# Query rotation on VectorE with units of 128 rows, and score maxima in one operation per pair of heads

## The edit

The pairs' rows are laid out as three units of 128 rows (own tokens of head 0, of head 1, and the halo of both). VectorE sums the squares with the mean and epsilon in the same operation, multiplies by the cosines and sines while GpSimd takes the power, adds, and then norms. The query stage gets separate raw slots and split slots for its weights. The factors of the tokens are made beside blocks 0 to 4. In the second layer, bias, negation and minimum with the sink are one operation per pair of heads; the last split of the output goes from GpSimd to ScalarE and VectorE.

```diff
-        held = before.depth if before is not None else 0
+        held = before.raw_depth if before is not None else 0
...
-                sp.wait_ge(before.used, max(...) + 1)
+                sp.wait_ge(before.lo_made if before.apart else before.used, max(...) + 1)
...
-        self.ws = WeightStream(nc, "query_w", keep["ring"], blocks, 6, early=6, gains=gains)
+        self.ws = WeightStream(nc, "query_w", keep["ring"], blocks, 6, early=6, gains=gains, raw_depth=6)
...
+            ctx.enter_context(nc.sbuf_tensor("q_ring_place", [P, ws.raw_depth, PER_BLOCK * BANK], F32))
-            q_rows = sb("q_rows", [P, TRIPLE, 2, SLABW])
+            q_rows = sb("q_rows", [P, TRIPLE, UNITS, QW])
...
-            at(end_of[0] - 4, "diagonal", 0)
-            at(end_of[0] + 1, "spread", 0)
-            at(end_of[0] + 2, "pick", 0)
+            at(0, "diagonal", 0)
+            at(2, "spread", 0)
+            at(4, "pick", 0)
...
-                    at(end_of[s] + 2, "norm", i)
+                    at(end_of[s] + 3, "norm", i)
...
 # GpSimd
                 def root(i):
                     pool.wait_ge(q_summed, i + 1)
-                    for kind_n, (a, b) in enumerate(kinds):
-                        r = r_head[:, i % TRIPLE, kind_n, :, :]
-                        nc.gpsimd.tensor_scalar(r, r, 1.0 / (b - a), EPS, ALU.mult, ALU.add).then_inc(rh_mean, 1)
-                    ...
-                    nc.gpsimd.tensor_tensor(r, r, power[:, 0:8], ALU.pow).then_inc(rh_ready, 1)
-                def rotate(i):
-                    ...                     # three products and a sum for each of two tiles
+                    r = r_head[:, i % TRIPLE, :, :].rearrange("p a b -> p (a b)")
+                    nc.gpsimd.tensor_tensor(r, r, power[:, 0:2 * UNITS], ALU.pow).then_inc(rh_ready, 1)
...
 # TensorE
                 def turn(i):
-                    pe.wait_ge(q_rotated, 2 * i + 2)
-                    pe.wait_ge(n_normed, 2 * i + 2)
+                    pe.wait_ge(q_normed, 2 * i + 2)
...
+                        nc.tensor.transpose(to[:, :, 0:CHUNK], q_rows[:, i % TRIPLE, 2, a:b], ident[:, :])
                         for y in range(2):
-                            for t, first in ((1, 0), (0, CHUNK)):
-                                ...
+                            last = nc.tensor.transpose(to[:, y, CHUNK:LIVE], q_rows[:, i % TRIPLE, y, a:b], ident[:, :])
...
+                        if i == 0:
+                            pe.wait_ge(r_rows_made, 1)
+                            pe.wait_ge(rx_ready, 1)
...
 # ScalarE
-                        for n, rows in tiles:
-                            nc.scalar.activation(q_rows[0:rows, i % TRIPLE, n, :], out[0:rows, n, 0:SLABW], ACT.Copy,
-                                                 scale=r_q[0:rows, n:n + 1]).then_inc(q_copied, 1)
+                        nc.scalar.activation(q_rows[:, i % TRIPLE, 0:2, :], out[:, 0, 0:SLABW].rearrange("p (h c) -> p h c", h=2),
+                                             ACT.Copy, scale=r_q[:, 0:1])
+                        for h in range(2):
+                            last = nc.scalar.activation(q_rows[h * CHUNK:(h + 1) * CHUNK, i % TRIPLE, 2, :],
+                                                        out[0:CHUNK, 1, h * QW:(h + 1) * QW], ACT.Copy, scale=r_q[0:CHUNK, 1:2])
...
 # VectorE
                 def sum_heads(i):
-                    ...                     # 2 tiles x 2 heads x 2 kinds
+                    for unit in range(UNITS):
+                        for kind_n, (a, b) in enumerate(kinds):
+                            part = q_rows[:, i % TRIPLE, unit, a:b]
+                            last = nc.vector.tensor_tensor_reduce(
+                                out=q_squares[:, unit, a:b], in0=part, in1=part, scale=1.0 / (b - a), scalar=EPS,
+                                op0=ALU.mult, op1=ALU.add, accum_out=r_head[:, i % TRIPLE, kind_n, unit:unit + 1])
+                def multiply(i):
+                    ...
+                    q = q_rows[:, i % TRIPLE, :, NOPE:QW]
+                    nc.vector.tensor_tensor(by_cos[:, :, :], q, cos[:, :, :], ALU.mult)
+                    nc.vector.tensor_tensor(by_sin[:, :, 0:HALF], q[:, :, HALF:], sin[:, :, 0:HALF], ALU.mult)
+                    nc.vector.tensor_tensor(by_sin[:, :, HALF:], q[:, :, 0:HALF], sin[:, :, HALF:], ALU.mult)
+                def add(i):
+                    dve.wait_ge(q_products, 3 * i + 3)
+                    nc.vector.tensor_tensor(q_rows[:, i % TRIPLE, :, NOPE:QW], by_cos[:, :, :], by_sin[:, :, :], ALU.add)
                 def norm_heads(i):
+                    add(i)
                     dve.wait_ge(rh_ready, i + 1)
-                    ...                     # 2 kinds x 2 tiles
+                    for kind_n, (a, b) in enumerate(kinds):
+                        ...
+                        part = q_rows[:, i % TRIPLE, :, a:b]
+                        nc.vector.tensor_tensor(part, part, along(r_head[:, i % TRIPLE, kind_n, :], b - a), ALU.mult)
...
 # second layer, VectorE
-                    nc.vector.tensor_tensor(flat(biased[b][:, :, :]), banks[:, SCORE, :], flat(bias[:, b, :, :]), ALU.add)\
-                        .then_inc(s_biased, 1)
-                    nc.vector.tensor_reduce(neg_max[b][:, :], biased[b][:, :, :], AX.X, ALU.max, negate=True)
-                    nc.vector.tensor_tensor(neg_max[b][:, :], neg_max[b][:, :], neg_sink[...], ALU.min).then_inc(maxed, 1)
+                    for m in range(PAIRS):
+                        last = nc.vector.tensor_tensor_reduce(
+                            out=neg_biased[b][:, m, :], in0=banks[:, SCORE, m * P:(m + 1) * P], in1=bias[:, b, m, :], scale=-1.0,
+                            scalar=neg_sink[:, g * PAIRS + m:g * PAIRS + m + 1], op0=ALU.add, op1=ALU.min,
+                            accum_out=neg_max[b][:, m:m + 1])
+                    last.then_inc(maxed, 1)
...
 # second layer, TensorE, before a score
-                        pe.wait_ge(s_biased, u)
+                        pe.wait_ge(maxed, u)
...
 # second layer, last split of the output: ScalarE, then VectorE
+                            nc.scalar.activation(o_hi[:, m * PAIRS:(m + 1) * PAIRS, 0:OWN], o_gated[:, :, :], ACT.Copy)
+                            nc.vector.tensor_tensor(o_lo[:, heads, 0:OWN], o_gated[:, :, :], o_hi[:, heads, 0:OWN].bitcast(F32),
+                                                    ALU.subtract).then_inc(last_split, 1)
```

More of the change, by code:

```diff
@@ L91, in load_early @@
     def load_early(self, sp, before=None):
-        held = before.depth if before is not None else 0
+        held = before.raw_depth if before is not None else 0
         for n in (*range(held, self.early), *range(min(held, self.early))):
             if n < held:
-                sp.wait_ge(before.used, max(m for m in range(len(before.blocks)) if m % held == n) + 1)
+                sp.wait_ge(before.lo_made if before.apart else before.used,
+                           max(m for m in range(len(before.blocks)) if m % held == n) + 1)
             self.start_load(sp, n)
@@ L587 @@
     TRIPLE = 3
+    UNITS = 3
     def __init__(self, nc, io, keep):
@@ L632, in build @@
             cq_hi, cq_lo = sb("cq_hi", [P, KR, LIVE], F32R), sb("cq_lo", [P, KR, LIVE], F32R)
[L633 to L636, removed]
+            q_squares = sb("squares", [P, SUB, LIVE])
+            c_raw = q_squares[:, :, :]
+            r_head = sb("r_head", [P, TRIPLE, 2, UNITS])
+            by_cos, by_sin = (sb(n, [P, UNITS, ROPE]) for n in ("by_cos", "by_sin"))
             banks = ctx.enter_context(nc.psum_tensor("q_banks", [P, 8, BANK], F32))
@@ L708, in _ @@
                 for to, a, b in ((cos[:, :, :], 0, ROPE), (sin[:, :, 0:HALF], HALF, ROPE), (sin[:, :, HALF:], 0, HALF)):
-                    nc.gpsimd.tensor_tensor(to, to, over(rope_gain[:, a:b], P, 2, b - a), ALU.mult).then_inc(tables_made, 1)
+                    nc.gpsimd.tensor_tensor(to, to, over(rope_gain[:, a:b], P, UNITS, b - a), ALU.mult).then_inc(tables_made, 1)
                 pool.wait_ge(tables_made, 3)
@@ L720, in root @@
                     pool.wait_ge(q_summed, i + 1)
-                    for kind_n, (a, b) in enumerate(kinds):
-                        r = r_head[:, i % TRIPLE, kind_n, :, :]
-                        nc.gpsimd.tensor_scalar(r, r, 1.0 / (b - a), EPS, ALU.mult, ALU.add).then_inc(rh_mean, 1)
-                    pool.wait_ge(rh_mean, 2 * i + 2)
-                    r = r_head[:, i % TRIPLE, :, :, :].rearrange("p a b c -> p (a b c)")
-                    nc.gpsimd.tensor_tensor(r, r, power[:, 0:8], ALU.pow).then_inc(rh_ready, 1)
-                def rotate(i):
[L729 to L732, removed]
-                    for n, rows in tiles:
[L734 to L745, removed]
-                for i in range(PAIRS_A):
[L747 to L751, removed]
+                    r = r_head[:, i % TRIPLE, :, :].rearrange("p a b -> p (a b)")
```

(62 more changed lines are left out.)

45 lines of the change are left out of this document (25 added, 20 removed).

## The program it belongs to

```python
def mla_layer(x, ...):
    h = rmsnorm(x, norm_g)
    c_q, c_kv, k_r, gate = split(h @ w_in)              # 512, 512, 64, 2048 columns
    q = (rmsnorm(c_q, q_norm_g) @ w_uq).reshape(B, S, 16, 128 + 64)
    q_n = rmsnorm(q[..., :128], qn_g)                    # per head
    q_r = rope(rmsnorm(q[..., 128:], qr_g), cos, sin)    # per head
    ...
    return x + (attention(q, k, v) * silu(gate)) @ w_o

def swa_layer(x, ...):
    ...
    s = where(valid, q @ k.T * scale + bias, NEG)
    p = softmax(concatenate([s, sink]))[..., :-1]        # maximum over scores and sink
    o = p @ v
    return x + (o * silu(gate)) @ w_o
```

## The kernel as it stood

| | before |
|---|---|
| median of 3 runs | 965.6 us (962.43 to 1030.53) |
| profiled execution, its own time | 964.98 us |
| its span, slowest core | 963.1 us (cores 952.6 to 963.1) |
| mean granted TensorE clock | 0.964 on the slowest core |
| busy TensorE / VectorE / ScalarE / GpSimd | 863.0 / 596.6 / 541.8 / 287.7 us |

### Its profile

The page is one execution under the profiler, slowest core; times in us unless marked ns, Lnnn a source line. Parts: engine busy times, 40 slices in busy tenths (PEclk is TensorE's granted clock), DMA queues, the critical chain, the costliest instruction groups (busy, mean ns, idle before and its releaser), DMA issues. The chain is left out here.

```text
span 963.1 us, 14553 instructions; the slowest of 8 cores (952.6 to 963.1 us)
## 1 busy us (share of the span) xinstructions
PE 863.0 (90%) x5546; PEld 786.2 (82%) x5546; DVE 596.6 (62%) x1007; ACT 541.8 (56%) x1120; POOL 287.7 (30%) x405
## 2 busy tenths in 40 slices
PE   5999968988795999999999999977999987889797
PEld 5999957977785999899999899966999865767565
DVE  3534356377784246555555656455779498998965
ACT  4455466456462465666555666553556566777553
POOL 0012230073933433224333223310112044632400
PEclk9999979899997999999999999997999999999999
DMA  8855366554451001000001004003688597889776
GB/s 211 241 189 179 128 183 191 147 177 147 131 171 45 23 25 43 23 22 24 22 23 45 23 23 132 23 22 110 208 263 294 153 292 255 258 251 296 221 205 210
DMA packets 42629, 135.51 MB, mean 141 GB/s; under 512 B 8000, under 2 KB 8448, under 8 KB 40896
## 3 DMA queue, kind: packets, MB, share of 16 engines
q1 hardware_dynamic: 42560, 134.58, 45.3%
HBM read 133.52 MB, written 1.05 MB: 140 GB/s over the span
## 5 line engine op out<-in xcount | busy, mean ns | idle before, releaser
L145 DVE TENSOR_TENSOR sl_second_w_lo<-ring,sl_second_w_hi 128x1024 fp32r<-128x1024 f32 x136 | 175.8, 1313 | 59.9 <-ACT sl_second_w_hi L131 59.1
L131 ACT ACTIVATE sl_second_w_hi<-ring 128x1024 fp32r<-128x1024 f32 x136 | 140.3, 1055 | 70.2 <-PE sl_banks L166 19.3
L164 PE MATMUL la_kv<-la_kv_w_hi,c_hi 128*128 128x256 f32 x512 | 150.4, 294 | 7.3 <-DVE la_kv_w_lo L145 7.3
L166 PE MATMUL la_kv<-la_kv_w_hi,c_lo 128*128 128x256 f32 x512 | 145.8, 285 | 0.0
L165 PE MATMUL la_kv<-la_kv_w_lo,c_hi 128*128 128x256 f32 x512 | 145.7, 285 | 0.0
L174 PE MATMUL q_banks<-x_both,q_query_w_hi 128*128 128x384 f32 x320 | 103.8, 391 | 8.6 <-DVE q_query_w_lo L150 8.6
L164 PEld LDWEIGHTS la_kv<-la_kv_w_hi,c_hi 128*128 128x128 f32 x512 | 98.8, 193 | 7.5 <-DVE la_kv_w_lo L145 7.5
L165 PEld LDWEIGHTS la_kv<-la_kv_w_lo,c_hi 128*128 128x128 f32 x512 | 98.9, 193 | 0.0
L166 PEld LDWEIGHTS la_kv<-la_kv_w_hi,c_lo 128*128 128x128 f32 x512 | 98.7, 193 | 0.0
L1077 POOL TENSOR_SCALAR la_r_k<-la_r_k 128x2 f32<-128x2 f32 x64 | 28.1, 439 | 202.2 <-ACT la_k_squares L1203 201.1
L175 PE MATMUL q_banks<-x_both,q_query_w_lo 128*128 128x192 f32 x320 | 84.6, 264 | 0.0
(11 more groups left out here) (266 smaller groups left out, 2313.5 us busy)
## 6 DMA issues: line engine op xcount, KB each, us to landing
ring<-in_b_in_blocks SPq DMA_DIRECT2D x64, 512.0 KB, 6.3
ring<-in_gate_blocks SPq DMA_DIRECT2D x32, 512.0 KB, 4.7
ring<-in_oa_blocks SPq DMA_DIRECT2D x32, 512.0 KB, 8.4
ring<-in_ob_blocks SPq DMA_DIRECT2D x32, 512.0 KB, 6.8
ring<-in_x_rows SPq DMA_DIRECT2D x8, 1024.0 KB, 6.3
ring<-in_ukv_blocks SPq DMA_DIRECT2D x16, 512.0 KB, 3.5
ring<-in_q_blocks SPq DMA_DIRECT2D x16, 384.0 KB, 3.2
ring<-in_x_tiles SPq DMA_DIRECT2D x5, 1024.0 KB, 9.4
```

Of the source, the lines that this page charges most:

```text
L131: self.nc.scalar.activation(hi, raw, ACT.Copy).then_inc(self.hi_made, 1)
L145: self.nc.vector.tensor_tensor(lo, raw, hi.bitcast(F32), ALU.subtract).then_inc(self.lo_made, 1)
L164: nc.tensor.matmul(to, a_hi, b_hi, start=clear, stop=False, skip_group_check=True)
L166: return nc.tensor.matmul(to, a_lo, b_hi, start=False, stop=last, skip_group_check=True)
```

## Forecast, written ahead of the run

TensorE was taken to set the pace in the query stage, its gaps being waits; 16.0 + 4.6 + 2 + 1.5 - 3 = 21.1 us less gave 944.5 us. Range leaning upwards: over 2% faster 0.57, within 2% 0.41, slower 0.02.

## Timing with the edit

Run time went down by 4.2%.

| | before | after |
|---|---|---|
| median | 964.88 us (4 runs) | 925.15 us (924.97 to 954.15, 4 runs) |
| ratio | | 0.958 (0.956 to 0.960) |
| profiled execution, span of its slowest core | 964.98, 963.1 us | 923.3 us |
| busy TensorE / VectorE / GpSimd | 863.0 / 596.6 / 287.7 us | 863.0 / 586.2 / 225.9 us |
| first matmul of a query slab to first matmul of the attention stage | 133.5 to 311.1 = 177.6 us | 134.2 to 274.9 = 140.7 us |

What follows compares the result with a forecast made beforehand.

Steps and rivals of the forecast that it cites:

- the sum: Whole kernel: 16.0 + 4.6 + 2 + 1.5 - 3 = 21.1 us less, so 944.5 us.
- VectorE makes the products, so all 16.0 us of waiting for the rotation go: Query stage: TensorE's transposes no longer wait for GpSimd's rotation, 16.0 us less over eight pairs.
- VectorE has room for the rotation: Query stage: two sums and two norms less per pair pay for most of four new elementwise operations.
- The waits, taken at their length, as the whole of the gain: Query stage: gain counted only as TensorE waits removed, 16.0 + 4.6 + 2 us.
- The factors of the tokens take away 4.6 us: Ahead of the first gate slab: making token factors earlier removes the small matmul's 4.6 us wait.
- The separate raw slots give 2 us: Query stage: weight loads run ahead, taking 2 us off 8.6 us of split-weight waits; one 5.6 us wait stays.
- The last split gives 1.5 us, the score bank costs 3: Second layer: split leaving GpSimd saves 1.5 of 2.5 us; score bank freed 0.8 us later loses 3 us.
- The range: Whole kernel: leans upwards, as part may be given back where the second layer waits for its weights.
- The rival named for the other side: VectorE's late norms keep the 16 us transpose wait, score bank costs 1 us on eight uses: about 970 us; no own chance.

## Looking back

### Why the prediction was wrong

The forecast was 944.5 us, and the kernel took 925.2. The direction and the stage were right; the gain of 39.7 us was nearly twice the 21.1 forecast. In the query stage the kernel gave 36.9 us where the sum had 22.6, and from the attention stage to the end 4.5 us where the sum had a loss of 1.5.

**Main cause.** Before, a pair's way from its sums of squares over GpSimd's root and rotation to its transposes took longer than TensorE has between two pairs: GpSimd was busy 8.8 us per pair and the transposes stood 9 us apart, where without waits they stand 5.2 us apart. TensorE waited for the rotation (16.0 us), VectorE stood for the root (19.4 us), and the granted clock was 0.94 in the three stretches between the pairs' slabs, in which the transposes lie. After, both waits are gone, the clock there is 1.00, and these stretches take 59.9 us for 88.1. What does it is not the move of the rotation to VectorE: with the rotation alone given back to GpSimd they take 60.2 us, and the kernel 925.9 us. The largest part came with the layout in units of 128 rows: with the rotation and the mean still on GpSimd and the norm where it was, the stretches took 68.1 us for 88.1, and the kernel 935.9 us. That kernel had the separate raw slots too, which are worth 1.0 us of these stretches in the changed kernel; what they would give on the old layout no run shows. The mean folded into the sums and the norm a block later, together, gave the next 7.9 us.

GpSimd's busy time alone does not explain it. With the rotation left out of the kernel before, GpSimd had only 3.1 us per pair, well under 5.2, and the stretches still took 72.7 us, 12.8 more than after. VectorE still stood 16.1 us for the root there. A norm one block later took 4.3 of these 12.8 us.

**"VectorE makes the products, so all 16.0 us of waiting for the rotation go."** They went, but the reason given was false: with the rotation alone given back to GpSimd the changed kernel took 925.9 us. The time of the rotation on GpSimd was not a fixed price. Its eight operations took 6.3 us per pair before; in the new layout four took 2.9 us with the norm where it was and 2.4 us with the norm a block later. The size was right for another change: with the rotation left out altogether the kernel before lost 15.4 us of those stretches. That it fits here is luck.

**"VectorE has room for the rotation."** This held: VectorE's busy time in the query stage fell from 118.3 to 111.1 us, and TensorE has no wait for a norm left. In the stretches ahead of the first pair and between the slabs it was busy 84.3 us with the rotation on either engine, as its sums of squares took longer beside a rotation on GpSimd (0.43 us for 0.22 over 128x64).

**The waits, taken at their length, as the whole of the gain.** This is the step that failed by most. The sum had 22.6 us for the query stage (16.0 + 4.6 + 2), and the stage gave 36.9. TensorE's idle time did fall by 22.7 us, with some luck in the terms: 3.6 us for the token factors, as a wait of 1.0 us stands in their place, and 3.0 us for split weights. But the sum left out that TensorE ran at 1.2 GHz for part of the stage: the granted clock was 0.94 in the stretches with waits and 0.87 ahead of the first pair, and 1.00 and 0.96 after, worth up to 10.0 us. Two transposes fewer per pair gave 2.2 us more, and 1.6 us have no cause found. TensorE's busy time in the stage agrees in size: 146.6 us before and 132.7 after, 13.9 us less. One run shows it on a single wait: with the token factors alone moved, TensorE was idle 4.3 us less ahead of the first pair, and that stretch became 7.2 us shorter, at a clock of 0.93 for 0.87. The Trainium skill, in "TensorE: Matmul & The Clock Gate", section Terms, takes the throttled time times one half as the penalty at half rate. That gives the same as the share below 1 times the length, used here.

**"The factors of the tokens take away 4.6 us."** With them alone moved, the stretch ahead of the first pair fell from 48.7 to 41.5 us and the kernel's time by 0.7% (0.1 to 1.3%), some 4 to 7 us: the mechanism was right, the clock in that stretch came on top.

**"The separate raw slots give 2 us."** With them taken back the changed kernel took 927.6 us for 925.2, in executions of another series. ScalarE's waits for loads rise from 2.9 to 25.7 us, TensorE's stretches between the slabs by 1.0 us and the one ahead of the first pair by 1.6. A cost of about 2 us fits; the times don't hold it apart from nothing.

**"The last split gives 1.5 us, the score bank costs 3."** The stages from the attention to the end gave 4.5 us instead of losing 1.5: with the old second layer put back the changed kernel took 930.4 us. The combined operation took 0.345 us instead of 0.28, so the bank of the scores in PSUM was held longer as forecast, but TensorE's wait for it rose by 1.9 us (4.8 to 6.7, means of the cores, without the two of the changed kernel that had a low clock there) and not by 3. The wait for the last split fell by 1.2 us (3.1 to 1.9), near the forecast. The step that the sum left out lies behind the scores: TensorE's waits for the low part of the transposed probabilities and for the probabilities fell by 1.8 and 1.2 us. That leaves some 2 us of the 4.5 without a cause.

**The range** leaned upwards for gains given back in the second layer. None were: from the attention stage on the kernel was shorter too. The rival named for the other side, norms so late that the transposes wait the same 16 us for VectorE, did not come about, and its terms, put into the prediction's own sum, give 965.5 us and not 970.

**What stays open.** The folded mean and the later norm gave nothing on the old layout (968.9 us, ratio 1.003) and 7.9 us of the stretches on the new one. The two were not separated, nor were the units' fewer operations from their other timing and from the separate raw slots. Without rotation, the later norm alone took 4.3 us from the stretches, while VectorE's stand for the root fell from 16.1 to 10.5 us.

### What to carry to other kernels

When a helper engine is slower per item than the main engine, compare its busy time per item with the main engine's period (8.8 to 5.2 us here). That tells who sets the pace, but not what the relief will give: with the rotation gone GpSimd had 3.1 us, and the stretches gave 15.4 of the 28.2 us, as other waits stood behind the first. To each wait that goes, add what the clock gives back: 4.3 us less idle made one stretch 7.2 us shorter. Ask of every slow operation what runs beside it before moving it; the same rotation on the same engine took 6.3 us in one layout and order and 2.4 in another. And give each part of a combined change its own run: the one in the change's name was worth 0.3 us of 28.2 once the rest stood.

### What the runs showed of the hardware

Some of GpSimd's operations took longer when VectorE worked beside them on two tensors in SBUF. In the kernel before, the product over 128x128 took 2.36 us in the mean where the one over 64x128 took 0.48; in time order, VectorE comes to two low parts of weights, 1.40 us, half a microsecond after the long one begins. With the norm moved by a block, the same product took 0.61 us in a place without low parts beside it (the third line):

```profile
199.95 2.44 POOL L735 TENSOR_TENSOR q_by_cos<-q_q_rows,q_cos 128x128 f32<-128x128 f32 x1 [0.60 <-DVE q_q_rows L948]
...
203.11 0.50 POOL L735 TENSOR_TENSOR q_by_cos<-q_q_rows,q_cos 64x128 f32<-64x128 f32 x1
```

```profile
207.68 0.61 POOL L731 TENSOR_TENSOR q_by_cos<-q_q_rows,q_cos 128x128 f32<-128x128 f32 x1 [0.60 <-DVE q_q_rows L944]
```

In that kernel the power over 128x8 (the root) took between 1.64 and 4.08 us, a long one beside about 2.5 us of low parts (1.64 + 2.5 = 4.1). The Trainium skill's page "SBUF — State Buffer", section Who interferes with whom, says that the two engines share one pair of ports as an exclusive lock: the second to issue blocks until the first is done, and a VectorE instruction with two SBUF inputs contends with a GpSimd instruction that reads SBUF. The long power agrees, as it began 0.2 us after the low parts. So do VectorE's sums of squares beside a rotation on GpSimd, 0.43 us for 0.22 in the mean: there it was VectorE that took longer, while GpSimd's product over 128x192 took 0.60 us. Three cases don't show it: the long product began before the low parts and still took 2.44 us, the changed kernel's power took 1.37 us with 0.92 us of low parts beside it, and in the changed kernel with the rotation back on GpSimd a power that began 0.16 us after 2.7 us of low parts took 1.77 us. So moving an operation by a block can move such a stretch rather than end it, and a GpSimd duration of one kernel is no price for the next.
